# A first expert round with its own instruction orders, visit lists built in three parts, and a fourth idle product ahead of it

## The chip, the cores and the metric

The kernel runs on one core of a Trainium2 chip. The metric is the device time of one execution in microseconds (us). Work is spread over five engines that run side by side and meet at semaphores: TensorE (PE, with its weight loads PEld), VectorE (DVE), ScalarE (ACT), GpSimd (POOL) and SyncE (SP), which only issues transfers.

## The reference: one decoder layer

The layer runs over 1024 prompt rows and 32 sample rows of width 1024. It mixes tokens (a gated recurrent branch and dilated attention side by side), then sends each row to two of sixteen experts, which is the part that the change touches:

```
g_idx     = top-1 of 4 expert groups            (softmax weight p_group)
expert_id = top-2 of the 4 experts in the group (softmax weights * p_group)
hg, hu = u @ w_exp_gate[e], u @ w_exp_up[e]     # 1024 -> 512 each
act    = silu(hg) * hu * weight
out   += act @ w_exp_down[e]                    # 512 -> 1024
x      = LayerNorm(alpha * x + gate2 * out)
```

Everything is float32. An expert has three matrices of 2 MB each (gate, up, down).

## The kernel before

The function `routing` emits the code that sorts rows by expert, `experts` the rounds over the experts, `finish` the last sum and LayerNorm. Each is written as one block per engine, in which the order of the statements is the order of that engine's instructions; nothing reorders them. Engines wait for each other with `wait_ge` on semaphores, and a wait holds up everything behind it on its engine. `need(engine, s, n)` is such a wait for the nth use of a buffer to be over.

**A round.** Rows of an expert are gathered into tiles of 128 (the full tiles) and a remainder of up to 32 rows (the small tile). A round t handles the full tile t and the small tile t + 1. The weights of visit v (the small tile v and, where an expert begins, its full tile) are loaded into one buffer for gate and up and one for down. A new visit's gate load is issued once the small product of the visit before (`s_sg`) and VectorE's rest of gate (`s_used[GATE]`) are done with the buffer, the up load in the same way with `s_used[UP]`, and the down load with `small_down` and both engines' `rest_down`.

Full tiles are multiplied as three products of a split operand, a high part H and a rest L. ScalarE copies the high part of the weights (`split`, four copies for gate and four for up; `split_down`), VectorE subtracts it to get the rest (`rest`, four pieces each; `rest_down`, two of the four pieces of down, GpSimd the other two). `when_new` reads two entries of the list `turn` and does this only where the next full tile belongs to another expert. In TensorE's order a round is: `gate` (24 products), `up` (24), `small_gate_up` of the next small tile (32 narrow products, which need both loaded matrices), `turn_hidden` (transposes of the hidden tile), `turn` (transposes of the next rows, two halves), `turn_small`, `down` (12 products a half), `turn_small_hidden`, `down`, `small_down`.

**Names in the trace.** e_x are gathered rows and e_xs those of the small tile, e_psT and e_psB their transposes, e_xTh and e_xTl the high part and the rest of the turned rows, e_xsT the turned small rows, e_wgu the loaded gate and up matrices, e_wd the loaded down matrix, e_gateh, e_gatel, e_uph, e_upl, e_downh, e_downl their parts. e_psG holds gate and up products, e_th the gated value, e_h the hidden tile, e_th_s and e_h_s the same of the small tile, e_ys the small tile's result.

**The first round.** Before it VectorE computes the slots of all rows (`slots`), and `second` finds the expert of visit 1, so that its loads can start early. `visiting` (15 instructions) and `visited` (16) then build the lists of the visits: `turn` (which expert split a tile uses), `last`, `visit` and `column`. When they are complete, `s_all` lets SP, GpSimd and ScalarE read them. The kernel's round 0 is `weights_and_rows(0)` on ScalarE (lines 2755 to 2770, called in line 2790 behind a wait for `s_all`), `one_round(0)` on VectorE (line 2951), and on TensorE lines 3103 to 3114: three products of the identity matrix that feed nothing, the first rows' transposes, the small product of visit 0, `gate(0)`, the turn of the small hidden tile, `up(0)`, `small_down(0)`, `turn_small(1)`, and `rest_of_round(0)`. On VectorE the order is:

```
second_visit(v); x_half(0, 0); x_half(0, 1); rest(0, 0, UP)
small_hidden(0); visiting(v); visited(v); rest_down(0, 0); one_round(0)
```

In `one_round(t)` VectorE's `rest` of gate for the next expert stands ahead of `hidden(t)`.

## Time and profile before

| | |
|---|---|
| median of 3 runs | 1266.13 us (1265.08 to 1271.51) |
| the profiled execution | 1268.99 us, its span 1267.2 us |
| TensorE busy | 1151.8 us, 91% of the span |
| VectorE busy | 626.3 us, 49% |
| ScalarE busy | 502.7 us, 40% |
| GpSimd busy | 192.3 us, 15% |
| mean granted clock of TensorE | 0.946 of full speed |

Positions are us from the start of the span. The experts' routing begins near 699, their first rows are turned at 732, their rounds end near 1213. In a timeline row the first number is the start, the second the time, and the brackets hold the engine's idle time before it and what ended that. "issue" there means that the profile shows nothing that was waited for. PEclk 1.00 is TensorE's level of 2.4 GHz, 0.50 the level of 1.2 GHz; a value between is a stretch in which it changed.

### The profile page before, as it was taken

The numbers are of one execution on the slowest core, as the hardware profiler recorded it, in microseconds if no ns is written. First come the engines' busy times: TensorE is split into PE (matmuls) and PEld (weight loads), VectorE is DVE, ScalarE is ACT, GpSimd is POOL, SyncE is SP. The second block draws the span as 40 slices with busy tenths as digits, with TensorE's granted clock in tenths as the row PEclk, the third lists the DMA queues.
The fourth block names the chain that finished last, engine by engine and source line by source line (L and its number), as shares of the span: only waits on it lengthen the run. The fifth ranks groups of instructions, "written<-read, shape, count | busy, mean of one in ns | idle before, by whom it ended". The sixth has DMA issues, their size and how long they took to land. (4 is left out here: it accounts for less than half of the span.)

```text
span 1267.2 us, 23121 instructions
## 1 busy us (share of the span) xinstructions
PE 1151.8 (91%) x8121; PEld 840.3 (66%) x8122; DVE 626.3 (49%) x1187; ACT 502.7 (40%) x806; POOL 192.3 (15%) x175
## 2 busy tenths in 40 slices
PE   5999899999799999979998287999999999999885
PEld 3799787878455667727875256777777777777651
DVE  2457533433456766637644775663524424411137
ACT  2656444110255664413333325663533524421126
POOL 0000000000000000002343132223202112120056
PEclk8899899999899999988999588999999999999988
DMA  9996941229868988977664558889888897897464
GB/s 331 364 346 234 366 150 55 83 94 327 303 250 345 289 295 257 307 234 219 253 226 164 212 175 299 295 297 311 298 307 309 292 356 258 312 334 299 179 259 172
DMA packets 106431, 331.18 MB, mean 261 GB/s; under 512 B 13917, under 2 KB 24781, under 8 KB 99434
## 3 DMA queue, kind: packets, MB, share of 16 engines
q1 hardware_dynamic: 89226, 292.89, 66.5%
q0 software_dynamic: 6096, 21.24, 4.9%
q10 hardware_dynamic: 11040, 16.13, 3.5%
q8 instruction: 44, 0.72, 0.2%
q14 instruction: 25, 0.20, 0.0%
HBM read 300.91 MB, written 105.60 MB: 321 GB/s over the span
## 5 line engine op out<-in xcount | busy, mean ns | idle before, releaser
L585 PE MATMUL n_psA<-n_wh,u_h 128*128 128x512 f32 (+1 forms) x216 | 88.0, 407 | 0.4 <-DVE n_wl L849 0.4
L587 PE MATMUL n_psA<-n_wh,u_l 128*128 128x512 f32 (+1 forms) x216 | 86.0, 398 | 0.0
L586 PE MATMUL n_psA<-n_wl,u_h 128*128 128x512 f32 (+1 forms) x216 | 85.5, 396 | 0.0
L3016 PE MATMUL e_psA<-e_wgu,e_xsT 128*32 128x256 f32 x1152 | 67.4, 387 | 2.9 <-issue 2.4
L2899 DVE SCALAR_TENSOR_TENSOR e_th<-e_th,e_psG 128x512 f32<-128x512 f32 x18 | 12.4, 687 | 112.8 <-ACT e_th L2722 112.6
L2985 PE MATMUL e_psG<-e_gateh,e_xTh 128*128 128x512 f32 x144 | 59.3, 412 | 4.3 <-issue 4.3
L1302 ACT ACTIVATE lg<-lg,mn 128x128 f32<-128x128 f32 (+7 forms) x64 | 49.6, 777 | 25.8 <-DVE mn L1241 19.6
L2985 PE MATMUL e_psG<-e_uph,e_xTh 128*128 128x512 f32 x144 | 58.0, 403 | 0.0
L2986 PE MATMUL e_psG<-e_uph,e_xTl 128*128 128x512 f32 x144 | 57.8, 402 | 0.0
L2987 PE MATMUL e_psG<-e_upl,e_xTh 128*128 128x512 f32 x144 | 57.8, 402 | 0.0
L2987 PE MATMUL e_psG<-e_gatel,e_xTh 128*128 128x512 f32 x144 | 57.6, 400 | 0.0
L2986 PE MATMUL e_psG<-e_gateh,e_xTl 128*128 128x512 f32 x144 | 57.5, 399 | 0.0
L2847 POOL TENSOR_TENSOR e_downl<-e_wd,e_downh 128x1024 fp32r<-128x1024 f32 x20 | 52.0, 2621 | 36.6 <-ACT e_downh L2707 36.6
L3016 PEld LDWEIGHTS e_psA<-e_wgu,e_xsT 128*32 128x32 f32 x1152 | 36.7, 111 | 31.0 <-issue 10.3
L1236 DVE CUSTOM_DVE_ANT_0 lg<-a_psS,bias 128x512 f32<-128x512 f32 (+3 forms) x96 | 49.4, 551 | 10.8 <-DMA bias<-in_k_bias 6.6
L2880 DVE TENSOR_TENSOR e_gatel<-e_wgu,e_gateh 128x1024 fp32r<-128x1024 f32 x40 | 47.1, 1238 | 11.1 <-ACT e_gateh L2700 11.1
L2880 DVE TENSOR_TENSOR e_upl<-e_wgu,e_uph 128x1024 fp32r<-128x1024 f32 x40 | 48.5, 1273 | 7.0 <-issue 5.0
L1161 PE MATMUL a_psS<-kT,qT 64*128 64x512 f32 (+3 forms) x192 | 45.9, 558 | 5.1 <-DVE mn L1236 3.6
L2742 ACT COPY e_y<-e_psY 128x512 f32<-128x512 f32 x36 | 21.1, 586 | 69.3 <-PE e_psY L3049 42.6
L1145 POOL MEMSET a_mbias<- 128x1024 f32 x1 | 1.0, 951 | 308.6 <-POOLq L135 308.6
L2827 POOL COPY e_ids<-ids 128x1 int32 (+1 forms) x18 | 5.6, 311 | 273.7 <-PE e_psT L2972 273.7
L585 PEld LDWEIGHTS n_psA<-n_wh,u_h 128*128 128x128 f32 (+1 forms) x216 | 39.2, 181 | 11.4 <-DVE n_wl L849 0.9
(515 smaller groups left out, 2727.6 us busy)
## 6 DMA issues: line engine op xcount, KB each, us to landing
e_wgu<-in_w_exp_gate SPq DMA_DIRECT2D x18, 2048.0 KB
e_wgu<-in_w_exp_up SPq DMA_DIRECT2D x18, 2048.0 KB
e_wd<-in_w_exp_down SPq DMA_DIRECT2D x18, 2048.0 KB, 9.0
out_k_s<-in_cache_win_k SPq DMA_DIRECT2D x8, 4088.0 KB, 24.8
out_v_s<-in_cache_win_v SPq DMA_DIRECT2D x8, 4088.0 KB, 34.5
a_wring<-in_w_ada SPq DMA_DIRECT2D x16, 1024.0 KB, 5.4
n_wr<-in_w_in SPq DMA_DIRECT2D x20, 512.0 KB, 11.0
scratch_y<-e_y ACTq DMA_DIRECT2D x36, 256.0 KB, 7.3
```

The source lines that it names most:

```text
L585: nc.tensor.matmul(dst, lh, rh, start=(k == 0), stop=False)
L586: nc.tensor.matmul(dst, lh, rl, start=False, stop=False)
L587: last = nc.tensor.matmul(dst, ll, rh, start=False, stop=(k == KD - 1))
L1161: nc.tensor.matmul(psS[:, hh, k % 2, 0:m], qT[half, p, t * P:(t + 1) * P], kT[half, p, 512 * c:512 * c + m], start=True, stop=True).then_i ...
L1236: nc.vector.tensor_tensor_reduce(out=lg[:, s % 3, hh, 512 * c:512 * c + m], in0=psS[:, hh, k % 2, 0:m], in1=bias[:, lo:lo + m], scale=-0.1 ...
L1302: nc.scalar.activation(lg[:, s % 3, hh, 0:keys], lg[:, s % 3, hh, 0:keys], ACT.Exp, scale=-1.0, bias=mn[:, s % 3, hh, 0:1], accum_out=den[ ...
L2847: nc.gpsimd.tensor_tensor(wd[L_][:, k, :], ew["down"][:, k, :], wd[H_][:, k, :], ALU.subtract).then_inc(s_dp.sem, s_dp.unit)
L2880: nc.vector.tensor_tensor(w[j][L_][:, 2 * i:2 * i + 2, :], ew["gu"][:, j, 2 * i:2 * i + 2, :], w[j][H_][:, 2 * i:2 * i + 2, :], ALU.subtra ...
L2985: nc.tensor.matmul(dst, left[H_], right[H_], start=first, stop=False)
L2986: nc.tensor.matmul(dst, left[L_], right[H_], start=False, stop=False)
L2987: return nc.tensor.matmul(dst, left[H_], right[L_], start=False, stop=last)
L3016: last = nc.tensor.matmul(small_gu[SMALL * j:SMALL * (j + 1), :], xsT[:, k, :], ew["gu"][:, :, k, j * P:(j + 1) * P], start=(k == 0), stop ...
```

## The change

Rounds from the second on keep their code. The first round gets orders of its own on three engines.

- `visiting` is cut in two: its first five instructions, which make the list `turn`, stay in `visiting` and release a new semaphore `s_turn`; the other ten become `placing`. `visited` is as it was.
- VectorE: the first part moves ahead of the up matrix's rest, that rest is cut into two pieces of two, the small hidden tile stands between them, and the round's products with the gate and up results go around `placing` and `visited`. The rest of gate of the next expert moves behind the hidden tile.
- ScalarE: the small tile's tanh moves ahead of the second half of the rows; the high part of the next gate matrix waits for `s_turn` in place of `s_all` and moves ahead of the small rows of visit 1 and the small result of visit 0; the small rows of visit 2 move to the end of the round; the wait for `s_all` stands behind `weights_and_rows(0)`.
- TensorE: four idle products instead of three; `turn_small(1)` ahead of `small_down(0)`, `turn_small(2)` behind `small_down(1)`.

```diff
@@ visiting: the list of turns, then the rest on its own
-        st.after(nc.vector.tensor_copy(route["turn"][:, :], turn_f[0:1, :]))
+        st.link(nc.vector.tensor_copy(route["turn"][:, :], turn_f[0:1, :]))
+        v.sem_inc(s_turn.sem, s_turn.unit)
+
+    def placing(v):
...
@@ ScalarE: weights_and_rows
-                when_new(act, t + 1, split, GATE)
                 if not isinstance(t, int):
+                    when_new(act, t + 1, split, GATE)
                     when_new(act, t + 1, split, UP)
                 small_tanh(t + 1)
                 hidden(t)
                 x_half(t + 1, 0)
-                x_small(t + 2)
                 if isinstance(t, int):
                     when_new(act, t + 1, split, UP)
+                else:
+                    x_small(t + 2)
...
@@ ScalarE: the first round
             x_small(0)
+            small_tanh(0)
             x_half(0, 1)
             split_down(0, 0)
-            small_tanh(0)
             gate_tanh(0)
             small_hidden(0)
+            act.wait_ge(s_turn.sem, s_turn.at(1))
+            when_new(act, 1, split, GATE)
+            x_small(1)
             act.wait_ge(s_fill.sem, s_fill.at(NT))
             y_small(0)
-            x_small(1)
+            weights_and_rows(0)
             act.wait_ge(s_all.sem, s_all.at(1))
-            weights_and_rows(0)
...
+            x_small(2)
@@ VectorE: the first round
             x_half(0, 0)
+            visiting(v)
+            rest(0, 0, UP, [0, 1])
             x_half(0, 1)
-            rest(0, 0, UP)
+            small_hidden(0)
+            rest(0, 0, UP, [2, 3])
             v.sem_inc(s_used[UP].sem, 1)
-            small_hidden(0)
-            visiting(v)
-            visited(v)
             rest_down(0, 0)
             v.sem_inc(s_used_d[0].sem, 1)
-            one_round(0)
+            gated(0)
+            placing(v)
+            hidden(0)
+            visited(v)
+            small_hidden(1)
+            hidden_rest(0)
+            x_half(1, 0)
+            when_new(v, 1, rest, GATE)
+            v.sem_inc(s_used[GATE].sem, 1)
+            x_half(1, 1)
+            when_new(v, 1, rest, UP)
+            v.sem_inc(s_used[UP].sem, 1)
+            when_new(v, 1, rest_down)
+            v.sem_inc(s_used_d[0].sem, 1)
@@ TensorE: the first round
-            for _ in range(3):
+            for _ in range(4):
...
             up(0)
+            pe.wait_ge(s_she.sem, s_she.at(1))
+            turn_small(1)
             small_down(0)
-            turn_small(1)
-            rest_of_round(0)
+            small_gate_up(1)
+            turn_hidden(0)
+            turn(1, 0)
+            down(0, 0)
+            turn(1, 1)
+            turn_small_hidden(1)
+            down(0, 1)
+            small_down(1)
+            turn_small(2)
```

VectorE, from the first rows of the full tile to the next expert's gate matrix, in the kernel before (begun to turn_i is the first part of the list, ahead to last_i the second, unstarted on the third):

```order
L2895 TENSOR_TENSOR e_xTl<-e_psT,e_xTh 128x512 x2
L2880 TENSOR_TENSOR e_upl<-e_wgu,e_uph 128x1024 x4
L2911 SCALAR_TENSOR_TENSOR e_th_s<-e_th_s,e_psA 128x128
L2915 SCALAR_TENSOR_TENSOR e_h_s<-e_th_s,e_psA 128x128
L2482 TENSOR_TENSOR begun<-placed,table 128x496
...
L2487 TENSOR_TENSOR ahead<-free,free_rank 128x496
...
L2503 TENSOR_REDUCE unstarted<-no_full 128x1
...
L2888 TENSOR_TENSOR e_downl<-e_wd,e_downh 128x1024 x2
L2899 SCALAR_TENSOR_TENSOR e_th<-e_th,e_psG 128x512
...
L2880 TENSOR_TENSOR e_gatel<-e_wgu,e_gateh 128x1024
...
L2906 SCALAR_TENSOR_TENSOR e_h<-e_th,e_psG 128x512
```

The same place in the changed kernel:

```order
L2907 TENSOR_TENSOR e_xTl<-e_psT,e_xTh 128x512
L2483 TENSOR_TENSOR begun<-placed,table 128x496
...
L2892 TENSOR_TENSOR e_upl<-e_wgu,e_uph 128x1024 x2
L2907 TENSOR_TENSOR e_xTl<-e_psT,e_xTh 128x512
L2923 SCALAR_TENSOR_TENSOR e_th_s<-e_th_s,e_psA 128x128
L2927 SCALAR_TENSOR_TENSOR e_h_s<-e_th_s,e_psA 128x128
L2892 TENSOR_TENSOR e_upl<-e_wgu,e_uph 128x1024 x2
L2900 TENSOR_TENSOR e_downl<-e_wd,e_downh 128x1024 x2
L2911 SCALAR_TENSOR_TENSOR e_th<-e_th,e_psG 128x512
L2495 TENSOR_TENSOR ahead<-free,free_rank 128x496
...
L2918 SCALAR_TENSOR_TENSOR e_h<-e_th,e_psG 128x512
...
L2892 TENSOR_TENSOR e_gatel<-e_wgu,e_gateh 128x1024
```

The small hidden tile moves from behind four e_upl to behind two, the hidden tile e_h from behind both later parts of the list and four e_gatel to behind the second part alone, and e_gatel goes behind e_h.

On ScalarE the same stretch in the kernel before, from the high part of the down matrix to the next expert's gate matrix:

```order
L2707 CAST e_downh<-e_wd 128x1024 x4
L2727 ACTIVATE e_th_s<-e_psA 128x128
L2722 ACTIVATE e_th<-e_psG 128x512
L2737 COPY e_hsT<-e_psB 128x128
L2750 COPY e_ys<-e_psA 128x256
...
L2717 COPY e_xsT<-e_psB 128x256
...
L2700 CAST e_gateh<-e_wgu 128x1024 x4
```

And in the changed kernel:

```order
L2715 CAST e_downh<-e_wd 128x1024 x4
L2730 ACTIVATE e_th<-e_psG 128x512
L2745 COPY e_hsT<-e_psB 128x128
...
L2708 CAST e_gateh<-e_wgu 128x1024 x4
L2645 UNCONDITIONAL_BRANCH
L2725 COPY e_xsT<-e_psB 128x256
L2758 COPY e_ys<-e_psA 128x256
```

The four casts of the next gate matrix now stand ahead of the small rows e_xsT and the small result e_ys, for both of which TensorE's next small product waits; e_xsT has also moved ahead of e_ys and its four transfers.

## Rows read from the trace of the kernel before

**Rows 1.** Busy time by stretch: PE, PEld, DVE, ACT, POOL; then PEclk, DMA share, GB/s.

```profile
732.27:783.69 51.42, 40.45 (x311) 28.76 (x311) 35.45 (x60) 18.53 (x28) 13.64 (x12) 0.80 0.64 225
783.69:808.86 25.17, 24.96 (x194) 18.25 (x190) 15.45 (x17) 15.77 (x22) 7.88 (x6) 1.00 0.85 300
```

**Rows 2.** Timeline of TensorE from 725 to 799.

```profile
725.71 5.14 PE L3104 MATMUL e_psG<-ident 128*128 128x512 f32 x6
732.27 0.66 PE L2972 MATMUL e_psT<-ident,e_x 128*128 128x128 f32 x4 [1.43 <-DMA e_x<-scratch_u,ids]
...
734.10 5.16 PE L3016 MATMUL e_psA<-e_wgu,e_xsT 128*32 128x256 f32 x64 [0.55 <-ACT e_xsT L2717]
...
739.60 0.48 PE L2985 MATMUL e_psG<-e_gateh,e_xTh 128*128 128x512 f32 x1
...
748.80 0.47 PE L3031 MATMUL e_psB<-ident,e_h_s 128*128 128x128 f32 x1 [3.36 <-DVE e_h_s L2915]
748.93 0.78 PE L2985 MATMUL e_psG<-e_uph,e_xTh 128*128 128x512 f32 x1
...
757.12 1.93 PE L3082 MATMUL e_psA<-e_wd,e_hsT 128*32 128x256 f32 x32
...
762.01 3.66 PE L3016 MATMUL e_psA<-e_wgu,e_xsT 128*32 128x256 f32 x64 [2.35 <-issue]
770.38 1.11 PE L3024 MATMUL e_psH<-ident,e_h 128*128 128x128 f32 x4 [4.71 <-DVE e_h L2906]
...
783.69 0.50 PE L2985 MATMUL e_psG<-e_gateh,e_xTh 128*128 128x512 f32 x1
...
795.08 3.66 PE L3016 MATMUL e_psA<-e_wgu,e_xsT 128*32 128x256 f32 x64
798.95 0.66 PE L3024 MATMUL e_psH<-ident,e_h 128*128 128x128 f32 x4 [0.21 <-DVE e_h L2906]
```

**Rows 3.** The columns of rows 1, in stretches of 1 us.

```profile
734.00:735.00 1.00, 0.90 (x12) 0.53 (x16) 0.28 (x1) 0.00 (x0) 0.20 (x2) 0.50 0.00 0
...
748.00:749.00 1.00, 0.20 (x2) 0.20 (x2) 0.83 (x3) 0.00 (x0) 1.00 (x1) 0.50 0.21 80
...
755.00:756.00 1.00, 1.00 (x6) 0.82 (x5) 0.93 (x4) 0.00 (x0) 0.00 (x0) 1.00 0.63 238
```

**Rows 4.** Timeline of VectorE from 740 to 770.

```profile
741.11 6.79 DVE L2880 TENSOR_TENSOR e_upl<-e_wgu,e_uph 128x1024 fp32r<-128x1024 f32 x4
...
744.51 3.38 DVE L2880 TENSOR_TENSOR e_upl<-e_wgu,e_uph 128x1024 fp32r<-128x1024 f32 x1
...
748.67 1.97 DVE L2482 TENSOR_TENSOR begun<-placed,table 128x496 f32<-128x496 f32 x1
...
751.78 0.66 DVE L2487 TENSOR_TENSOR ahead<-free,free_rank 128x496 f32<-128x496 f32 x1
...
756.03 0.17 DVE L2503 TENSOR_REDUCE unstarted<-no_full 128x1 f32<-128x16 f32 x1
...
760.31 2.36 DVE L2888 TENSOR_TENSOR e_downl<-e_wd,e_downh 128x1024 fp32r<-128x1024 f32 x2
...
764.68 4.63 DVE L2880 TENSOR_TENSOR e_gatel<-e_wgu,e_gateh 128x1024 fp32r<-128x1024 f32 x4 [1.08 <-ACT e_gateh L2700]
```

**Rows 5.** Timeline of GpSimd, the rest of the first down matrix.

```profile
743.39 6.71 POOL L2847 TENSOR_TENSOR e_downl<-e_wd,e_downh 128x1024 fp32r<-128x1024 f32 x2 [1.52 <-ACT e_downh L2707]
```

**Rows 6.** Timeline of SyncE's queue: issues of the up matrices of visits 1 and 2.

```profile
748.20 0.40 SPq L2646 DMA_DIRECT2D e_wgu<-in_w_exp_up  x1
...
780.63 0.39 SPq L2646 DMA_DIRECT2D e_wgu<-in_w_exp_up  x1
```

**Rows 7.** Timeline of ScalarE: the gate matrix of visit 1.

```profile
762.98 3.88 ACT L2700 CAST e_gateh<-e_wgu 128x1024 fp32r<-128x1024 f32 x4 [1.17 <-issue]
```

**Rows 8.** Transfers of e_wd, all 18 issues.

```profile
DMA to landing us min/median/max: 7.4/9.0/17.9
```

**Rows 9.** The page's costliest groups: the gate matrices' rests on VectorE, four to an expert.

```profile
L2880 DVE TENSOR_TENSOR e_gatel<-e_wgu,e_gateh 128x1024 fp32r<-128x1024 f32 x40 | 47.1, 1238 | 11.1 <-ACT e_gateh L2700 11.1
```

More of the change, by code:

```diff
@@ L2294, in routing @@
     s_all = S("o_all")
+    s_turn = S("o_turn")
     s_list = S("o_list")
@@ L2485, in visiting @@
         st.link(nc.vector.tensor_scalar(turn_f[:, :], nbegun[:, :], -1.0, None, ALU.add))
-        st.after(nc.vector.tensor_copy(route["turn"][:, :], turn_f[0:1, :]))
+        st.link(nc.vector.tensor_copy(route["turn"][:, :], turn_f[0:1, :]))
+        v.sem_inc(s_turn.sem, s_turn.unit)
+    def placing(v):
+        st = tl
+        over = lambda x, n: x.unsqueeze(2).to_broadcast([P, x.shape[1], n])
+        under = lambda x, n: x.unsqueeze(1).to_broadcast([P, n, x.shape[1]])
         st.link(nc.vector.tensor_tensor(ahead[:, :, :], under(free[:, :], NE), over(free_rank[:, :], VISITS), ALU.is_lt))
@@ L2520, in visited @@
         st.link(nc.vector.tensor_copy(route["slot"][:, :, :], y_row[:, :, :]))
-    return load, prepare, tokens, exponentials, sums, slots, listed, second, visiting, visited, s_ready, s_all, s_list
+    return load, prepare, tokens, exponentials, sums, slots, listed, second, visiting, placing, visited, s_ready, s_turn, s_all, s_list
 def experts(nc, a, out, dram, ident, logits, route, ew, s_rows, s_fill, tables, s_tables, late_x, s_late):
@@ L2606, in experts @@
         tile_expert = lambda t: t[:, 0:(NT + 1) * NE].rearrange("p (t e) -> p t e", t=NT + 1)
-        load_routes, prepare, place_tokens, exponentials, sums, slots, listed, second_visit, visiting, visited, s_ready, s_all, s_list = routing(
+        load_routes, prepare, place_tokens, exponentials, sums, slots, listed, second_visit, visiting, placing, visited, s_ready, s_turn, s_all, s_list = routing(
             nc, a, ident, logits, route, ew, new_sem, sb, at_down, at_y, tile_expert(psY[:, 0, :]), tile_expert(psY[:, 1, :]), psH[:, 0, 0:COLS])
@@ L3028, in turn_small_hidden @@
                 pe.wait_ge(s_sh.sem, s_sh.at(v + 1))
-                pe.wait_ge(s_se.sem, s_se.at(1 if isinstance(v, int) and v == 0 else v + 2))
+                pe.wait_ge(s_se.sem, s_se.at(v + 1 if isinstance(v, int) else v + 2))
                 need(pe, s_she, v)
@@ L3084, in small_down, with one_round @@
                 last.then_inc(s_sd.sem, s_sd.unit)
-            def rest_of_round(t):
+            def one_round(t):
+                gate(t)
+                up(t)
                 small_gate_up(t + 1)
@@ L3095, in rest_of_round @@
                 small_down(t + 1)
-            def one_round(t):
-                gate(t)
-                up(t)
-                rest_of_round(t)
             sums(pe)
-            for _ in range(3):
+            for _ in range(4):
                 nc.tensor.matmul(psG[:, UP, :], ident[:, :], ident[:, :].unsqueeze(1).to_broadcast([P, QUAD, P]), start=True, stop=True)
```

## Prediction

> **What bounds the kernel now.** I read the busy time by stretch first. TensorE is busy 24.96 of 25.17 us in the kernel's round 1, all of it at 2.4 GHz, while the stretch from the first rows to the end of round 0 takes 51.42 us with TensorE busy 40.45 and a mean granted clock of 0.80 [rows 1]. So the rounds proper are bound by TensorE, and whatever moves the start of round 1 moves the end, unless a later round gives it back. TensorE's timeline then shows where the 51.42 us go [rows 2]. There are four idle pieces: 1.43 us for the first rows, 3.36 for the small hidden tile, 2.35 before the small product of visit 1, 4.71 for the hidden tile. Beside them the same work is slower at 1.2 GHz: the first small product takes 5.16 us against 3.66 later, and `up(0)` takes 757.12 − 748.93 = 8.19 us where `gate(0)`, also 24 products, takes 748.80 − 3.36 − 739.60 = 5.84. The one-microsecond rows show the clock at 0.50 in 734 to 735 and in 748 to 749, each time behind an idle piece [rows 3]. VectorE's timeline says why the waits are there: its order is four pieces of the up matrix's rest (6.79 us), then the small hidden tile, then all list building to 760.31, the rest of down, the next gate's rest, and only then the hidden tile [rows 4].
>
> **The change, part by part**, on the time axis of the trace before.
>
> *Fourth idle product.* Three take 5.14 us in six halves, 0.86 each [rows 2]. The clock is up by their end, so a fourth takes some 0.86 in all and fits into the 1.43 us in which TensorE waits for the first rows: price 0. If it ran at 1.2 GHz it would take 1.7 and cost 0.3. What it leaves is 0.6 us of idleness. I take it that the clock then holds through the first small product: 5.16 − 3.66 = 1.5 us gained; bounds 1.5 and −0.3.
>
> *Small hidden tile.* From the transposes of half the rows to VectorE's rest of them takes some 2 us (an estimate: transposes 0.66, a copy and a subtraction of like size), so VectorE has the first rows done at about 734.3. `visiting`'s first part lasted 751.78 − 748.67 = 3.11 us, of which 1.97 − 0.66 is a stall of its first instruction (below), so 1.8; two pieces of up at 1.16 (a quarter of 4.63) follow [rows 4], to 738.4. The first small product now ends at 734.10 + 3.66 = 737.8, the second half of the rows is done 2 us later, and the small hidden tile at 740.3, before `gate(0)` ends at 738.1 + 5.84 = 743.9. The 3.36 us go, and with them the low clock of `up(0)`: 8.19 − 5.84 = 2.35. `up(0)` then ends near 749.7 and is not held by the last two pieces, which end at 742.6. The first part of the list costs nothing there: VectorE idled until the second half of the rows.
>
> *Small rows and small result.* ScalarE does gate's high part (3.88 us [rows 7]) before the small rows. Gate of visit 1 has landed when DMA falls to 0.21 of its share in 748 to 749 [rows 3], or 1.5 earlier with the earlier clock; its casts end at 750.6. `turn_small(1)` and `small_down(0)` (1.93) end at 752.3, the result is copied at 752.8, and the small product of visit 1 starts at 752.9: 0.6 us idle in place of 2.35. Up's load must be there too. VectorE is done with it at 742.9 in place of 748.2; its transfer queues behind gate's and took 748.20 to 755.7, 7.5 us, alone [rows 3, 6], so it is there at about 752.2.
>
> *Rest of down, the list, the hidden tile.* After 742.9 VectorE's two pieces of down and GpSimd's two come together. A piece of up that started 1.1 us after GpSimd's first took 3.38 us where its neighbours take 1.2, and `begun`, started during GpSimd's second, took 1.97 against 0.66 for its like [rows 4, 5]. So they alternate, 2.2 us a piece on GpSimd and 1.2 on VectorE, to 749.6. Then the gate product (0.7, an estimate from `ahead`, 0.66 for a tile of nearly the same size), `placing` (756.03 − 751.78 = 4.25) to 754.5, hidden tile to 755.2. TensorE asks for it when its small product ends, 752.9 + 3.66 = 756.6: the 4.71 us go. In their place `visited` (4.28) runs to 759.5, then small hidden tile and the hidden tile's rest to 760.8. TensorE needs that rest after its four high products of down, at 759.1: a new wait of 1.7 us.
>
> *To round 1.* From turning the hidden tile to the end of `small_down` round 1 takes 25.17 − (798.95 − 783.69) = 9.91 us, round 0 took 783.69 − 770.38 = 13.31, at the low clock [rows 1, 2]. With `turn_small(2)` only moved, I put the new one at 756.6 + 9.91 + 1.7 + 0.6 (for hand-overs) = 768.8. Round 1 starts 14.9 us earlier.
>
> *What is late next.* VectorE's chain did not shrink as much. Behind the hidden tile's rest it turns the rows (0.7) and does gate's rest (4.63, which used to stand before the hidden tile) to 766.9, rows again, then up's rest from 768.5. GpSimd's rest of down falls into it near 771.6, as above, and adds 2.2: up's buffer is free at 775.7 and its load for visit 2 issues 4.9 us earlier than at 780.63 [rows 6], not 14.9. With 7.5 us it lands at 783.2. The small product of visit 2 is due 795.08 − 783.69 = 11.39 us into round 1, at 780.2 [rows 2]. So TensorE waits 3.0 us; VectorE's pieces of down come behind GpSimd's, to 780.2, then gate of round 1, the next rest, and the hidden tile at 787.8, 0.9 after the small product ends. An idle piece of 3.0 lies between 2.35, behind which the small product still ran at the full rate (3.66), and 3.36, behind which 12 products ran slow; I add 0.7. The second hidden tile is then turned at 788.5 instead of 798.95. The order behind it is the old one, and VectorE is busy only 15.45 of 25.17 us [rows 1], so I expect it to keep what is left: 14.9 − 3.0 − 0.9 − 0.7, about 10.4 us.
>
> **A rule weighed.** The two stalls above, 3.38 and 1.97 us, end as GpSimd's instructions end [rows 4, 5]. The Trainium skill, "SBUF — State Buffer", section "Who interferes with whom", states that a VectorE instruction with two SBUF inputs and a GpSimd instruction that reads SBUF shut each other out for a whole instruction and do not share. The trace agrees, with 2.2 and 1.3 us of stall. Without the rule's stall on the second up rest its load would issue at 773.5 and TensorE's wait would be under 1 us, which is the second rival's sum; with it, the forecast's.
>
> **The sum.** The profiled execution took 1268.99 us, 2.86 above the median of 1266.13. Less 10.4 it would take 1258.6; against the median, 1255.7. I predict 1256.
>
> **The rivals.** (1) *The lateness stays, and the kernel gets slower.* If the late up load is late again in each round with new weights, about 3 us a round are lost. Forty rests are ten experts [rows 9], two of them in rounds 0 and 1, so up to eight rounds: 24 us against the 10.4, 1279.7. It decides where more than three or four rounds repeat it. For it speaks that a load waits for VectorE, which waits for TensorE; against it VectorE's ten idle microseconds in a round. (2) *The stall does not come*, since the two engines' pieces fall apart or the load is quicker: 13.5 to 14.9 us, 1252. (3) *Clock and loads are worse*: the fourth product does not hold the clock (1.5 lost), or up's load takes the 9.0 of the median down load [rows 8] (1.5 lost at visit 2): 7.5 to 9 us, 1258. (4) *ScalarE becomes the bound, and the change does not do what it says.* Its small rows now stand behind the gate casts, which wait for a transfer. Where gate lands at 748.2 nothing is lost; from 749 on every microsecond counts. At the longest landing of a down load, 17.9 [rows 8], the small product would start at some 761 and 3 us of gain remain, 1263; halfway, 1260.5. Against it: that long landing is one of 18, and the DMA share before this load is near zero [rows 3].
>
> **How the numbers follow.** Forecast (1253.5 to 1257.5) 0.45, rival 2 0.15, rival 3 0.20, rival 4 0.14, rival 1 0.06. A change of 0.5%, 6.3 us, is about what a measurement of this kernel can tell from none: faster means below 1259.8. That takes the forecast, rival 2, nearly all of rival 3 and a small part of rival 4: 0.80; same 0.14; slower 0.06. The range reaches from rival 2's better end, 1251, to rival 4's middle with some of its upper half, 1262; the forecast's own is 1253.5 to 1257.5.
>
> **What would show it.** In the new profile: PEclk 1.00 from the first rows to the start of round 1 and a first small product of 3.7 us; no wait of TensorE for the small hidden tile or the hidden tile in round 0, but one of 1 to 2 us for the hidden tile's rest; the stretch from the first rows to round 1 about 36.5 us instead of 51.42; the up load of visit 2 issued 6 to 7 us after round 1 starts; an idle piece of about 3 us before the small product of visit 2; later rounds of 25 to 26 us. The forecast is wrong if e_gateh of visit 1 starts well after 749, if the piece before visit 2's small product is over 5 us or missing, or if it comes back in later rounds.

## The result, and the profile after

The changed kernel took 1262.45 us (median of 12 runs, 1258.61 to 1267.92) and the one before, in the same session and with its three earlier runs, 1270.84 (12 runs, 1265.08 to 1277.85): a ratio of 0.9936, 95% interval 0.9916 to 0.9956. That is 8.4 us faster. The forecast was 1256.0, its range 1251 to 1262. A second measurement, in another session, is the first experiment below: 0.9913 (0.9880 to 0.9946).

The profiled execution of after took 1265.04 us, its span 1263.3, against 1268.99 and 1267.2 before. Its experts start later: the first rows are turned at 738.24, not at 732.27. From there to the end of the span it is 525.06 us, before it was 534.93. So the part that was changed is 9.87 us shorter, and 5.97 of that is hidden by a later start. All positions below are therefore also given from the first rows' transposes, as "+27.2" for 765.40.

The busy time by stretch, from the first rows to round 1's first gate product, and from there to the last products of round 1's down (columns as in [rows 1]):

```profile
738.24:774.93 36.69, 33.16 (x310) 23.88 (x311) 32.52 (x60) 17.96 (x28) 11.35 (x10) 1.00 0.72 257
774.93:803.00 28.07, 24.39 (x158) 18.60 (x157) 20.97 (x20) 15.61 (x22) 9.75 (x6) 0.94 0.90 324
```

Round 0 went from 51.42 us at a clock of 0.80 to 36.69 at 1.00. In the stretch behind it TensorE now stands idle for 3.7 us, where it was busy 24.96 of 25.17, and its clock is no longer 1.00.

TensorE's timeline (answers to [rows 2]):

```profile
731.82 5.93 PE L3126 MATMUL e_psG<-ident 128*128 128x512 f32 x8
738.24 0.66 PE L2997 MATMUL e_psT<-ident,e_x 128*128 128x128 f32 x4 [0.49 <-DMA e_x<-scratch_u,ids]
...
740.38 3.66 PE L3041 MATMUL e_psA<-e_wgu,e_xsT 128*32 128x256 f32 x64 [0.55 <-ACT e_xsT L2725]
...
750.07 0.27 PE L3056 MATMUL e_psB<-ident,e_h_s 128*128 128x128 f32 x1
...
760.51 3.66 PE L3041 MATMUL e_psA<-e_wgu,e_xsT 128*32 128x256 f32 x64 [2.10 <-DMA e_wgu<-in_w_exp_up]
764.10 0.66 PE L3049 MATMUL e_psH<-ident,e_h 128*128 128x128 f32 x4
...
765.43 1.20 PE L3066 MATMUL e_psY<-e_downh,e_hTh 128*128 128x512 f32 x4 [0.24 <-ACT e_hTh L2740]
766.70 0.50 PE L3073 MATMUL e_psY<-e_downh,e_hTl 128*128 128x512 f32 x1
...
774.93 0.50 PE L3010 MATMUL e_psG<-e_gateh,e_xTh 128*128 128x512 f32 x1
...
790.08 5.35 PE L3041 MATMUL e_psA<-e_wgu,e_xsT 128*32 128x256 f32 x64 [3.68 <-issue]
795.35 0.66 PE L3049 MATMUL e_psH<-ident,e_h 128*128 128x128 f32 x4
```

Eight halves of an idle product, 0.49 us idle, a first small product of 3.66: the first clock fall is gone. The waits of 3.36 and 4.71 have gone. The 2.35 before visit 1's small product has become 2.10 with another cause, the up load. New is 3.68 before visit 2's small product (the "issue" is the up load too, as ScalarE's rows below show), and this product takes 5.35 where the one before took 3.66.

VectorE and GpSimd (answers to [rows 4, 5]; the POOL row is from GpSimd's timeline):

```profile
749.00 6.45 DVE L2900 TENSOR_TENSOR e_downl<-e_wd,e_downh 128x1024 fp32r<-128x1024 f32 x2 [0.24 <-DVE e_upl L2892]
...
765.22 0.18 DVE L2528 CAST slot_i<-y_row 128x18 int32<-128x18 f32 x1
...
774.03 4.63 DVE L2892 TENSOR_TENSOR e_upl<-e_wgu,e_uph 128x1024 fp32r<-128x1024 f32 x4 [0.79 <-issue]
780.30 5.04 DVE L2900 TENSOR_TENSOR e_downl<-e_wd,e_downh 128x1024 fp32r<-128x1024 f32 x2 [1.65 <-issue]
```

```profile
778.33 5.92 POOL L2859 TENSOR_TENSOR e_downl<-e_wd,e_downh 128x1024 fp32r<-128x1024 f32 x2
```

The lists end at 765.40, +27.2, as worked out. GpSimd's pieces of visit 1's down begin 0.33 us before the up rest ends, when its last piece is already running: the rest keeps its 4.63, and the collision hits VectorE's down pieces (5.04 where two alone took 2.36 [rows 4]).

SyncE's issues (answer to [rows 6]), and ScalarE's casts, which start when a load is there (answer to [rows 7]):

```profile
744.25 0.40 SPq L2654 DMA_DIRECT2D e_wgu<-in_w_exp_gate  x1
749.06 0.39 SPq L2654 DMA_DIRECT2D e_wgu<-in_w_exp_up  x1
...
772.67 0.41 SPq L2654 DMA_DIRECT2D e_wgu<-in_w_exp_gate  x1
778.96 0.40 SPq L2654 DMA_DIRECT2D e_wgu<-in_w_exp_up  x1
```

```profile
755.27 3.89 ACT L2708 CAST e_gateh<-e_wgu 128x1024 fp32r<-128x1024 f32 x4 [4.24 <-DMA e_wgu<-in_w_exp_gate]
...
784.43 3.89 ACT L2708 CAST e_gateh<-e_wgu 128x1024 fp32r<-128x1024 f32 x4 [2.52 <-DMA e_wgu<-in_w_exp_gate]
789.91 3.89 ACT L2708 CAST e_uph<-e_wgu 128x1024 fp32r<-128x1024 f32 x4 [1.59 <-DMA e_wgu<-in_w_exp_up]
```

Subtract issue from cast: gate of visit 1 took 755.27 − 744.25 = 11.0 us, gate of visit 2 11.8, up of visit 2 10.95; up of visit 1, which TensorE waited for, 760.51 − 749.06 = 11.45. The prediction had used 7.5 for the up load of visit 2, and 9.3 for that of visit 1 (742.9 to 752.2, as it queues behind gate).

### The profile page after: what moved, and what is told of

Its sections match the earlier page's. It is cut to its first block and busy times, and to the rows that moved or that the text cites. A ratio compares the mean times of both kernels' runs of the same rounds, so it can differ in the third digit from the quotient of the medians.

```text
span 1263.3 us, 23128 instructions
## 1 busy us (share of the span) xinstructions
PE 1149.8 (91%) x8123; PEld 840.9 (67%) x8124; DVE 631.0 (50%) x1187; ACT 502.5 (40%) x806; POOL 193.0 (15%) x175
## 5 line engine op out<-in xcount | busy, mean ns | idle before, releaser
L2892 DVE TENSOR_TENSOR e_gatel<-e_wgu,e_gateh 128x1024 fp32r<-128x1024 f32 x40 | 47.1, 1238 | 10.4 <-ACT e_gateh L2708 10.0
L587 PEld LDWEIGHTS n_psA<-n_wh,u_l 128*128 128x128 f32 (+1 forms) x216 | 39.0, 180 | 11.6
## 6 DMA issues: line engine op xcount, KB each, us to landing
n_wr<-in_w_in SPq DMA_DIRECT2D x20, 512.0 KB, 11.1
```

The lines of the kernel that those rows point to most:

```text
L587: last = nc.tensor.matmul(dst, ll, rh, start=False, stop=(k == KD - 1))
L2892: nc.vector.tensor_tensor(w[j][L_][:, 2 * i:2 * i + 2, :], ew["gu"][:, j, 2 * i:2 * i + 2, :], w[j][H_][:, 2 * i:2 * i + 2, :], ALU.subtra ...
```

## The experiments

Four places are compared, each from the run's own first rows: R, round 1's first gate product; S, the transposes of round 1's hidden tile; the wait before visit 2's small product with that product's time; and the end of the span. Before: 51.42, 66.68, none with 3.66, 534.93. After: 36.69, 57.11, 3.68 with 5.35, 525.06. "One run" is a single time beside a median of the kernel before, and carries little.

**The kernel after once more.**

> The changed kernel once more, unaltered, to see what repeats. R is the time from the first rows' transposes to the first gate product of round 1 (before 51.42 us, after 36.69), S the time from the same start to the transposes of round 1's hidden tile (before 66.68, after 57.11). Theory: R and S repeat within 0.5 us, and the start itself (732.27 before, 738.24 after) moves by several us from run to run because the code ahead of it is the same in both kernels; the ratio is near 0.993. Rival: the change itself makes the stages ahead of the experts later, and the start is again near 738 or above; the ratio is then nearer to 0.997.

1260.27 us (6 runs) against 1271.69 (11 runs), 0.9913 (0.9880 to 0.9946). R 36.63, S 58.46, wait 5.23 with 5.21, end 525.15. R repeats, and the first rows were turned at 733.05, so the late start of the first profile is not a mark of the changed kernel. At visit 2 the same code had a stall 1.5 us longer, so a difference of S below some 1.5 us between single profiles shows nothing.

**The parts one by one.** The fourth idle product in the kernel before, and three in the kernel after:

```
only_idle, against before     -  for _ in range(3):   +  for _ in range(4):
three_idle, against after     -  for _ in range(4):   +  for _ in range(3):
```

> The kernel before with the fourth idle product alone. Theory: the clock holds through the first small product, which takes 3.7 us instead of 5.16; R falls by 1.5 from 51.42 to about 49.9, S to about 65.2. Rival: the clock falls a little later instead, in the transposes or in gate(0), and R stays at 51 or more.

> The changed kernel with three idle products. Theory: the clock is low in the first small product, which takes 5.2 us; R is 36.7 + 1.5 = 38.2 and S 58.6, since VectorE's chain up to the second up load starts later by the same 1.5. Rival: the later start is hidden in the wait for the up load of visit 1 or of visit 2, and S stays at 57.1.

With four, before's first small product took 3.66 instead of 5.16, R 49.35, end 534.04 (one run 1272.28). With three, after's took 5.28, R 37.88, end 527.35 (1262.25). The product is worth 1.2 to 2.1 us at R, alone and in company.

VectorE's own order (lists in three parts) in the kernel before, with ScalarE, GpSimd and TensorE as they were (an excerpt):

```
+  visiting(v)
+  rest(0, 0, UP, [0, 1])
...
+  rest(0, 0, UP, [2, 3])
...
+  gated(0)
+  placing(v)
+  hidden(0)
+  visited(v)
```

> VectorE's new order alone, with the old orders on ScalarE and TensorE (three idle products, gate's high part behind the wait for all lists). Theory: the waits for the small hidden tile and for the hidden tile go, but ScalarE now waits for lists that VectorE finishes later, so the high part of the hidden tile and of the next gate matrix come some 6 us later than in the changed kernel: R about 43, S about 61. Rival: VectorE's order brings all of it and ScalarE's order nothing: R about 38, S about 58.5.

R 47.89, but S 68.02 and the end 537.12, 2.2 us later than before (one run 1276.0). The waits for the small hidden tile and for the hidden tile went, and two others took their place (TensorE's timeline):

```profile
763.78 6.41 PE L3037 MATMUL e_psA<-e_wgu,e_xsT 128*32 128x256 f32 x64 [4.53 <-DMA e_wgu<-in_w_exp_up]
...
774.64 0.65 PE L3001 MATMUL e_psB<-ident,e_xs 32*128 32x32 f32 x8 [3.44 <-DMA e_xs<-scratch_u,e_ids_s]
```

The first is ScalarE's: its tanh of the small tile still stood behind the copies of down, VectorE waited 3.27 us for it, and the up load was issued at +18.3, not at +10.8 as in after. The second is TensorE's: it still turned visit 2's small rows ahead of down, and they are gathered only when all lists are done. So VectorE's order is worth nothing without the orders of the other two.

ScalarE in the kernel after: waiting for all lists, or with its small rows ahead of the gate casts:

```
wait_all       -  act.wait_ge(s_turn.sem, s_turn.at(1))
               +  act.wait_ge(s_all.sem, s_all.at(1))
small_first    the lines s_turn and when_new(act, 1, split, GATE) moved behind the small rows and the small result
```

> The changed kernel, but ScalarE waits for all lists (o_all) instead of the list of turns (o_turn) before the high part of the next gate matrix. Theory: the lists are complete 26.5 us after the first rows, the casts end at 31.5, and the small rows, the small result and the small product of visit 1 come behind them, 10 us later than now: R about 46, S about 66; so the split of the list is needed for the order. Rival: the new semaphore brings nothing since the casts wait for the gate load anyway: R 37, S 57.5.

> The changed kernel, but ScalarE copies the small rows of visit 1 and the small result of visit 0 before the high part of the next gate matrix, not behind it. In the changed kernel these copies end 1.2 us before the small product of visit 1 starts, which waits for its up load. Theory: that product starts no earlier (22.2 us after the first rows), and the casts, now behind four transfers, end some 7 us later, which reaches the hidden tile's high part: R about 38.2 and S about 58.8 instead of 36.7 and 57.1 to 58.5. Rival (ScalarE is the bound): the product starts 1 us or more earlier, R 35.5.

Waiting for all lists: R 49.68, S 69.81, one run 1274.54. TensorE's timeline has 12.41 us of idleness in one piece:

```profile
767.22 6.38 PE L3041 MATMUL e_psA<-e_wgu,e_xsT 128*32 128x256 f32 x64 [12.41 <-ACT e_ys L2758]
```

So, with ScalarE's new order, the early part of the list, which lets it cast before the rest is built, carries 13.0 of the 14.7 us of R. The small rows and the small result stand behind the same wait in this order; what the wait costs with them ahead of it was not run. Small rows first: R 37.54, S 59.80, end 527.94 (1262.68): the wait for the up load stays (2.04), and ScalarE's casts now hold the hidden tile:

```profile
761.69 1.20 PE L3066 MATMUL e_psY<-e_downh,e_hTh 128*128 128x512 f32 x4 [2.03 <-ACT e_hTh L2740]
```

Casts first is better by 0.9 us at R and by 2.8 at the end, in one profile.

**The loads.** If the two loads of a visit delay each other, then gate must be there sooner when up is held back until gate has landed (in every visit):

```
+  if j == UP:
+      sp.wait_ge(s_gu_w[GATE].sem, s_gu_w[GATE].at(v + 1))
```

> The changed kernel, but SyncE issues each up load only when the gate load before it has landed, so that the two never run side by side. Theory (the two loads share the transfer engines and delay each other): the gate load of visit 1 lands 8.7 us after its issue as in the kernel before, not 11, so its casts start 2.3 us earlier; up lands when it did, since the bytes are the same: R 36.7, S 57 to 58.5. Rival (the loads are slow for another reason, such as the gathers and the stores beside them): gate of visit 1 still takes 11 us, up lands 3 us later, R about 39.5 and S about 60.

R 42.30, one run 1275.01. With no other weight load beside it gate still took 11.0 us, so for gate sharing with up is refuted (SyncE's issue, then ScalarE's cast):

```profile
747.21 0.40 SPq L2656 DMA_DIRECT2D e_wgu<-in_w_exp_gate  x1
```

```profile
758.17 3.89 ACT L2710 CAST e_gateh<-e_wgu 128x1024 fp32r<-128x1024 f32 x4 [4.20 <-DMA e_wgu<-in_w_exp_gate]
```

It was not alone, though: GpSimd's gather of round 1's rows was issued at 748.64. Up, issued behind gate, took 8.4 where it had taken 11.45, so up does pay for the gate load beside it. The DMA share in the last microseconds of the gate load (columns as in [rows 1]):

```profile
755.00:756.00 1.00, 1.00 (x6) 0.81 (x5) 1.00 (x2) 0.00 (x0) 1.00 (x1) 1.00 0.79 305
756.00:757.00 1.00, 1.00 (x6) 0.82 (x5) 1.00 (x1) 0.00 (x0) 1.00 (x1) 1.00 0.15 57
757.00:758.00 1.00, 1.00 (x6) 0.81 (x5) 1.00 (x1) 0.00 (x0) 0.32 (x1) 1.00 0.03 12
```

The data has nearly all moved by 756.2, and the cast starts at 758.17. The fall of the DMA share is thus some 2 us ahead of the time at which anyone can use the load. The cast starts behind the last of the sixteen signals that the load sends: the trace's semaphore updates have fifteen of them by 757.07 and the last at 758.05. The prediction read its 7.5 us, and the expectation above its 8.7, from such a fall [rows 3]. In the trace of the kernel before the last signals of visit 1's loads came at 750.18 for gate, 10.7 us after its issue at 739.48, and at 756.97 for up, 8.8 after its own.

**VectorE's list chain.** Four ways to end it sooner or take the collision with GpSimd out of it, all in the kernel after:

```
pool_after     GpSimd: +  pool.wait_ge(s_used_d[0].sem, s_used_d[0].at(1))   ahead of rest_down(0, 0)
fetch_late     GpSimd: fetch(1) moved behind rest_down(0, 0)
no_lock        GpSimd (leaves out its half of that rest): +  nc.gpsimd.memset(wd[L_][:, k, :].bitcast(F32), 0.0)   for its two pieces of rest_down(0, 0)
vector_down    VectorE: all KF pieces of rest_down(0, 0); GpSimd none
```

> The changed kernel, but GpSimd starts its two pieces of the first down matrix's rest only when VectorE's two are done. Theory (an instruction of the one engine shuts out those of the other that read two operands from SBUF): VectorE's two pieces take 2.4 us instead of 6.45, but GpSimd's two now fall into the second part of the list and stretch that by up to 4 us, so that the hidden tile and the up load of visit 2 move by 1 us at most: R 36.7, S 56.5 to 58.5. Rival (no such lock in the list's instructions): VectorE's chain is 4 us earlier, the up load of visit 2 too, S about 54.

> The changed kernel, but GpSimd gathers the full rows of round 1 behind its two pieces of the first down matrix's rest, some 9 us later, so that the 0.5 MB are not moved in the middle of the gate load of visit 1. Theory (the two loads queue, the gather takes its share from the first, and a load's semaphore comes some 2 us after its data): gate and up of visit 1 land 1 to 1.3 us earlier, the small product of visit 1 starts 21 us after the first rows instead of 22.2, R is about 35.5; S stays at 57 to 58.5, because the loads of visit 2 are issued when VectorE is done and VectorE is no earlier. Rival (round 1's start sets everything behind it): S falls with R, to about 56.

> The changed kernel, in which GpSimd writes zeros in place of its two pieces of the first down matrix's rest (it leaves out half of that rest), so that it reads nothing from SBUF while VectorE does its two. Theory: VectorE's two take 2.4 us instead of 6.45, nothing else is stretched, VectorE's chain is 4.1 us earlier and so are the loads of visit 2; the wait for the small product of visit 2 shrinks from 3.7 to 5.2 us to under 2, the clock no longer falls there: S about 53.5, R 36.7 as before, since visit 1's loads set it. Rival (the transfers bound visit 2, not VectorE): S stays at 57.

> The changed kernel, but VectorE does all four pieces of the first down matrix's rest and GpSimd none. Theory: four pieces without a stall take 4.7 us in place of two with it in 6.45, so VectorE's chain and the loads of visit 2 are 1.7 us earlier: R 36.7, S about 55.3. Rival: GpSimd's help was worth its stall, VectorE's chain is later, S 57 or more.

| | R | S | wait at visit 2, product | end | one run |
|---|---|---|---|---|---|
| pool_after | 36.71 | 57.04 | 3.60, 5.35 | 525.06 | 1263.73 |
| fetch_late | 38.20 | 58.28 | 3.74, 4.94 | 524.94 | 1258.31 |
| no_lock | 36.99 | 57.37 | 3.63, 5.35 | 526.55 | 1260.60 |
| vector_down | 37.17 | 57.40 | 3.49, 5.35 | 525.26 | 1261.73 |

None moves S by more than the same code moves it.

In fetch_late gate of visit 1 was there after 9.5 us (SyncE's issue, ScalarE's cast):

```profile
737.96 0.40 SPq L2654 DMA_DIRECT2D e_wgu<-in_w_exp_gate  x1
```

```profile
747.44 3.89 ACT L2708 CAST e_gateh<-e_wgu 128x1024 fp32r<-128x1024 f32 x4 [2.71 <-DMA e_wgu<-in_w_exp_gate]
```

So it was in the two later kernels with this edit, "both" and late_all (9.5 and 9.6), against 10.7 to 11.1 in the twelve other profiles of the kernel after and its variants in which ScalarE was waiting for it. The gather of round 1's rows beside it therefore costs the load some 1.5 us. TensorE's wait before visit 1's small product fell from 2.10 to 0.64. R did not follow, because TensorE, 1.2 us earlier, now met the wait for the hidden tile's rest that the prediction had forecast, and ran the next products slower:

```profile
760.45 0.80 PE L3073 MATMUL e_psY<-e_downh,e_hTl 128*128 128x512 f32 x1 [1.58 <-DVE e_hTl L2932]
```

In pool_after VectorE's two pieces took 2.36 instead of 6.45, but the lost time came back in the list (its VectorE timeline):

```profile
747.79 2.36 DVE L2901 TENSOR_TENSOR e_downl<-e_wd,e_downh 128x1024 fp32r<-128x1024 f32 x2 [0.25 <-DVE e_upl L2893]
...
750.99 2.32 DVE L2495 TENSOR_TENSOR ahead<-free,free_rank 128x496 f32<-128x496 f32 x1
...
754.05 1.54 DVE L2497 SCALAR_TENSOR_TENSOR gap<-no_full,gap 128x16 f32<-128x16 f32 x1
```

In no_lock no stall was left, and then VectorE waited for visit 1's small product, which waits for the up load (2.08). Two chains thus end at visit 2's loads at about the same time: VectorE's lists, and visit 1's up load with its small product. Shortening one alone leaves the other: visit 2's up load was issued at +41.0 in no_lock and at +40.9 in fetch_late, +40.7 in after. Both shortened, all pieces on VectorE and the late gather:

> VectorE does all four pieces of the first down matrix's rest, and GpSimd gathers round 1's full rows when VectorE is done with them. Theory: both gains, R about 35.5 and S about 55, 1.5 to 3 us less than the changed kernel, ratio to the kernel before near 0.991. Rival: the gather comes too late for round 1's rows and R rises to 37 or more.

1261.76 (6 runs) against 1273.13 (11), 0.9912 (0.9880 to 0.9944): R 36.89, S 59.79, wait 5.27 with 6.23. Visit 2's gate load was issued 0.44 us sooner, as visit 1's small product began 0.44 sooner, but this load now took 14.1 us.

**What runs beside visit 2's loads.** While they start, GpSimd gathers the rows of round 2 and ScalarE stores the first result. Both moved behind them, one at a time and together:

```
late_x     GpSimd: fetch(2) moved behind fetch_small(3) and rest_down(1)
late_y     SyncE: +  sp.dma_start(dram["y"][0:P, half * 512:(half + 1) * 512], y[:, half, :])   behind visit 2's gate and up
           ScalarE: its two stores of round 0 left out
late_xy    both;   late_all    both, and the edits of the kernel "both"
```

> The kernel after, except that GpSimd gathers the full rows of round 2 only behind the small rows of visit 3 and its rest of visit 1's down, some 13 us later than in the kernel after. Theory (visit 2's loads land late because the gather and the y stores take the DMA engines beside them; the gate load of visit 2 took 11.4 to 14.1 us where the one with nothing beside it took 11.0): gate of visit 2 lands about 1.3 us earlier, in 10.5 us or less, TensorE's wait before visit 2's small product is 2.5 us or less in place of 3.7, and the hidden tile of round 1 is turned 55.5 to 56.5 us after the first rows (57.1 in the kernel after). Rival (the time lies in the load itself, from issue to semaphore, and not in what runs beside it): gate still takes 11 us or more, the wait stays at 3.3 to 3.7, the hidden tile comes at 57 us.

> The kernel after, except that the two halves of the first round's result are stored by SyncE behind its issue of visit 2's gate and up loads, not by ScalarE as they are finished. Theory (the stores share the DMA engines with visit 2's gate load): gate of visit 2 lands about 1 us earlier, the wait before visit 2's small product falls from 3.7 to some 2.5 us, the hidden tile of round 1 is turned at 55.8 to 56.5 us after the first rows. Rival (stores are 0.5 MB in all and hidden; the gather alone is what counts): 57 us, wait 3.3 to 3.7.

> Both of the two edits together: round 2's full rows gathered some 13 us later, and the first round's two stores behind visit 2's loads. Theory (what runs beside the loads makes them late): gate and up of visit 2 land 1.5 to 2.5 us earlier, the wait before visit 2's small product is 2.5 us or less and no clock falls behind it (small product 3.7 us instead of 5.35), the hidden tile of round 1 is turned at 53.5 to 55 us after the first rows, and the kernel's ratio to the one before is 0.989 to 0.990 (0.9913 to 0.9936 for the kernel after). Rival (the 11 us from issue to semaphore are the load's own): the hidden tile stays at 57 us, the ratio at 0.991 to 0.994; if the late gather makes the rows of round 2 late there, the end moves back instead.

> As the last one, and in addition VectorE does all four pieces of the rest of the first down, and GpSimd gathers round 1's full rows behind it. Theory (two chains, of VectorE's lists and of up's landing at visit 1, both end at visit 2's loads; with both a little shorter and nothing beside the loads, the stall goes): hidden tile of round 1 at 52.5 to 54.5 us, ratio 0.988 to 0.990. Rival (VectorE's extra pieces put its lists back by what the lock took, and the loads are slow by themselves): 57 us or later, ratio 0.991 to 0.994.

| | gate, up of visit 2 | up issued | S | wait, product | end | time, ratio |
|---|---|---|---|---|---|---|
| after | 11.8, 10.95 | +40.7 | 57.11 | 3.68, 5.35 | 525.06 | 0.9936, 0.9913 |
| late_x | under 10.8, 10.7 | +40.9 | 55.41 | 3.43, 3.66 | 524.27 | 1258.37 (one run) |
| late_y | 10.8, 9.2 | +43.4 | 57.98 | 4.40, 5.35 | 528.02 | 1264.88 (one run) |
| late_xy | 9.0, 9.6 | +44.7 | 59.37 | 5.12, 4.96 | 525.97 | 0.9909 (0.9879 to 0.9940) |
| late_all | 10.0, 9.3 | +42.0 | 57.84 | 4.84, 6.39 | 526.19 | 0.9905 (0.9880 to 0.9931) |

The theory held for gate: with both away it was there in 9.0 us in late_xy, 2.7 sooner, in 10.0 in late_all, 1.7 sooner. The same load took 11.8 in after and 13.2 in its repetition. In the first microseconds behind its issue the DMA moved 220 and 167 GB/s in after, at shares of 0.81 and 0.75, and 408 some microseconds later (columns as in [rows 1]):

```profile
772.24:774.24 2.00, 1.78 (x32) 0.94 (x32) 0.96 (x3) 0.65 (x2) 0.00 (x0) 1.00 0.81 220
774.24:776.24 2.00, 2.00 (x18) 1.66 (x15) 2.00 (x2) 1.49 (x2) 1.06 (x1) 1.00 0.75 167
...
778.24:780.24 2.00, 2.00 (x10) 1.59 (x10) 0.42 (x1) 0.67 (x2) 1.94 (x2) 1.00 1.05 408
```

By the trace's packets, those first bytes are the store's and the gather's; the load's own begin at 775.16, 2.5 us after its issue, where those of visit 1's gate load began 1.1 us after theirs. But the stall did not go, because the prediction's own collision now came in the three kernels without ScalarE's stores. GpSimd began its pieces 3.2 us after VectorE's up rest began (774.51 − 771.34 in late_y), in after 4.3 (778.33 − 774.03): early enough to hold its last piece. VectorE's timelines of late_y, where it took 6.83 us, and of late_lock, the next kernel:

```profile
771.34 6.83 DVE L2900 TENSOR_TENSOR e_upl<-e_wgu,e_uph 128x1024 fp32r<-128x1024 f32 x4 [0.77 <-issue]
```

```profile
771.82 4.63 DVE L2904 TENSOR_TENSOR e_upl<-e_wgu,e_uph 128x1024 fp32r<-128x1024 f32 x4 [0.80 <-issue]
778.27 6.69 DVE L2912 TENSOR_TENSOR e_downl<-e_wd,e_downh 128x1024 fp32r<-128x1024 f32 x2 [1.82 <-issue]
```

So up's load issues 8.45 us behind gate's instead of 6.3, and the 2.2 us are lost there; in late_xy the clock fell at visit 1's small product too (5.35 us). In late_all R was 35.22, 1.5 us less than in after, and the stall took it back. The last pair takes the collision away too, and measures the late gather alone once more:

```
late_lock, against late_xy     +  pool.wait_ge(s_used[UP].sem, s_used[UP].at(2))   ahead of when_new(pool, 1, rest_down)
```

> The kernel with the late gather and the late stores, and in addition GpSimd's pieces of visit 1's down wait until VectorE is done with the rest of visit 1's up, so that GpSimd no longer stretches that rest (6.83 us in the kernel with late stores, 4.63 in the kernel after) and visit 2's up load issues 6.3 us behind its gate load and not 8.45. Theory (visit 2's loads are late by what runs beside them and by the stretched rest, both needed): gate lands 9 to 9.5 us after its issue, up 9.5 to 10 us, the wait before visit 2's small product is 2 to 3 us with the clock up behind it, the hidden tile of round 1 is turned at 54 to 55.5 us after the first rows (57.1 in the kernel after, 55.4 with the late gather alone), ratio 0.988 to 0.990. Rival (VectorE's down pieces then collide in place of the up rest, which puts the next gate load back, and the stall is as before): 57 us or more, ratio 0.991 to 0.994.

> The kernel with the late gather alone once more, with rounds. Theory (its 1.7 us less to round 1's hidden tile come from the gate load that lands 1 us earlier, and from the clock that holds behind a wait of 3.4 us): hidden tile of round 1 at 55 to 56 us, the end 0.5 to 1.5 us nearer to the first rows than in the kernel after (525.1), ratio 0.988 to 0.992. Rival (the clock behind a wait of 3.4 us holds or falls by chance): hidden tile at 57 us, ratio as that of the kernel after, 0.991 to 0.994.

late_lock: gate 9.2, up issued 6.3 behind it and there after 10.5, wait 3.67 with 5.35, S 56.94, end 527.05; 1263.13 (6 runs) against 1271.27 (11), 0.9926 (0.9903 to 0.9948). The rest was whole, but the stores and the small gather now fall beside up: the wait is as before. S is that of after, and still the end is 2.0 us later: the late gather makes round 2's rows late, as the expectation of late_xy had feared (TensorE's timeline of late_lock; 0.48 and 0.59 us in late_x and late_x_again).

```profile
794.93 0.65 PE L3009 MATMUL e_psT<-ident,e_x 128*128 128x128 f32 x4 [1.19 <-DMA e_x<-scratch_u,e_ids]
```

late_x_again: wait 2.04, but the clock fell at both small products (5.29 and 5.35), S 57.43, end 527.76; 1259.48 (6 runs), 0.9908 (0.9888 to 0.9927). The 1.7 us of the first run were the clock's (3.66 for 5.35 at visit 2), and no version here beats the kernel after by more than its uncertainty.

## Why the prediction was wrong

**The step that failed is the sum's level.** "Against the median, 1255.7" took 10.4 us from 1266.13, a median of three runs. Over twelve runs the kernel before is at 1270.84, and its median was 1271.27 to 1274.25 in four later sessions. The three were 4.7 us low, and 10.4 from 1270.84 is 1260.4; the 2.0 us from there to 1262.45 lie within the interval of the measured gain (5.6 to 10.7 us). The profiled execution, 1268.99, was nearer. It was itself an early one: the first rows were turned at 731.7 to 740.5 in twenty profiles of code that is the same up to there but for one idle product, with 732.27 the second earliest and 734.7 the median. By the starts of the same TensorE instructions, after was 0.5 us ahead of before at 151, 2.9 behind at 176, 3.2 behind at 529 and 6.1 behind at 581, so the late start came in two places, both in code that is the same. At the second, in 510 to 600, the granted clock was 0.91 and 0.89 in before and 0.85 and 0.83 in after (columns as in [rows 1]).

```profile
510.00:570.00 60.00, 50.70 (x637) 28.42 (x626) 30.68 (x44) 16.81 (x22) 2.21 (x6) 0.91 0.82 264
570.00:600.00 30.00, 28.24 (x112) 22.58 (x113) 22.32 (x28) 11.95 (x13) 6.15 (x3) 0.89 0.70 214
```

```profile
510.00:570.00 60.00, 52.24 (x658) 31.11 (x650) 31.25 (x43) 17.24 (x21) 1.64 (x1) 0.85 0.90 286
570.00:600.00 30.00, 25.52 (x110) 19.70 (x110) 19.01 (x28) 12.99 (x14) 2.22 (x6) 0.83 0.64 202
```

Why the clock is lower there in one execution than in another stays open. The range of 1251 to 1262 held the doubts about the change and none about the base.

**The gain was right: 10.4 worked out, 9.6 at S and 9.9 at the end in the profile, 8.4 and 11.4 in the two measurements.** Rival 3's 7.5 to 9 fits the 8.4 too, and half of its condition, an up load of 9.0 or more, was met; the two measurements do not tell the two sums apart. Step by step:

- *Fourth idle product*: as predicted, clock held, 1.5 us at the small product; only_idle and three_idle show it.
- *Small hidden tile*: its wait and the low clock of up(0) went; 24 products took the full rate. Right.
- *Small rows*: worked out, 0.6 of the 2.35 left, held by ScalarE; measured 2.10, held by the up load, which took 11.45 us from its issue, not 9.3. ScalarE was ready only 0.8 us before it (759.69), and later than worked out, so rival 4 was close behind: on the prediction's axis e_gateh of visit 1 started at 749.3, not at 746.7, since the landing of gate had been read from the fall of the DMA share.
- *Hidden tile and its rest*: a wait of 1.7 for the rest was forecast; none came beside 0.24 for the high part. VectorE was on time (+28.4, +28.5 worked out), but TensorE came 1.6 us late by the term above. The two errors cancel by luck, and round 1 starts 14.7 us earlier, not 14.9. In fetch_late, where TensorE came 1.2 us sooner, the wait was there, 1.58 us.
- *What is late next*: the place was right, the wait 3.68 for 3.0, the clock 1.7 for 0.7, and the 0.9 for the hidden tile did not come (TensorE turned it straight behind the small product). It is two mis-sized terms again: up issued 2.7 us earlier than worked out (+40.7, not +43.4), since GpSimd's pieces just missed the up rest, and landed 3.45 later than 7.5. Where they did not miss it (late_y and late_xy), the rest took the 2.2 us more that were forecast, and the load came in 9.2 to 9.6.
- *Later rounds*: rival 1 is out. S to the next hidden tile is 25.54 us (before 25.74), and from S to the end it is 467.95 (before 468.25), so the stall does not come back.

**The rule weighed.** The Trainium skill, "SBUF — State Buffer", section "Who interferes with whom", has a VectorE instruction with two SBUF inputs and a GpSimd instruction that reads SBUF contend, under an exclusive lock. The traces agree: VectorE's pieces of down took 5.04 and 6.45 us beside GpSimd's, 2.36 alone. They also show that moving GpSimd's pieces moves the loss to whatever VectorE runs then (pool_after, late_lock). Rival 2's condition, up's rest unhurt, was met in after, and its time still did not come, because the load was longer.

**What stays open.** Loads of 2 MB took 8.4 to 14.1 us from issue to use. The gather beside it accounts for 1.5 of gate's 11.0 at visit 1 (fetch_late), gathers and stores for 1.7 to 2.7 of gate's 11.8 at visit 2 (late_all, late_xy). Why gate of visit 2 took 11.8 in one profile of the kernel after and 13.2 in the other, beside the same transfers, is not settled. Neither is what decides whether TensorE's clock falls behind a wait.

## What to carry to other kernels

A gain of 10 us on 1270 needs a base as good as the gain: subtract from the profiled execution or from a dozen runs, and put the spread of the base into the range. Read a load's time from issue to the first instruction that waited for it, not to the fall of the DMA share. Where two chains of about equal length release the same transfer, an edit that shortens one of them moves nothing, and an edit that moves work of GpSimd can move its collision with VectorE along.

## What the runs showed of the hardware that was not expected

- The length of an idle piece alone did not decide whether TensorE's clock fell behind it. Visit 1's small product ran at full rate after 2.13 us of idleness in late_lock and slowly after 2.13 in late_x_again (5.29); visit 2's ran at full rate after 3.43 in late_x and slowly after 2.04 in late_x_again:

```profile
756.31 5.29 PE L3044 MATMUL e_psA<-e_wgu,e_xsT 128*32 128x256 f32 x64 [2.13 <-DMA e_wgu<-in_w_exp_up]
785.99 5.35 PE L3044 MATMUL e_psA<-e_wgu,e_xsT 128*32 128x256 f32 x64 [2.04 <-issue]
```

```profile
784.06 3.66 PE L3044 MATMUL e_psA<-e_wgu,e_xsT 128*32 128x256 f32 x64 [3.43 <-issue]
```

- The collision between VectorE and GpSimd held up a very small instruction as well: in pool_after a VectorE instruction on 16 elements a partition took 1.54 us beside GpSimd's pieces, and the same one 0.18 in after without them.
- A gather of 128 rows by GpSimd beside a 2 MB load put the load back by some 1.5 us: 9.5 to 9.6 us from issue to use in three kernels without it, 10.7 to 11.1 in twelve with it.
